# A wait on GpSimd ahead of the issue of the compression weights and constants

## The edit

One wait is added ahead of the two calls at step 3 of GpSimd: it goes on only when `ready` is at least 1. GpSimd has no wait before step 3 otherwise, and its order of transfers stays as it is.

```diff
         if n == 10:
             pool.dma_start(c.pages[:, :], io["page_table"].rearrange("s (o p) -> o (s p)", o=1)).then_inc(kept, 16)
         if n == 3:
+            pool.wait_ge(ready, 1)
             tables.weights(pool)
             tables.pool_later(pool)
         if n == 0:
```

## The computation

```python
def compress_block(rows, w1, w2):
    h = jax.nn.gelu(jnp.einsum('bnjgd,jde->bnge', rows.astype(jnp.float32), w1.astype(jnp.float32)))
    return jnp.einsum('bnge,ef->bngf', h, w2.astype(jnp.float32))

def trunk_layer(x, ...):
    xn = rms_norm(x, norm1_g)
    z = xn @ w_in
    q, kv, nsa_gl, hq, hf, hi, hg, mg = jnp.split(z, SPLIT_IDX, axis=-1)
    q = rms_norm(q.reshape(B, L, NSA_HEADS, HEAD_DIM), q_norm_g)
    kv = kv.reshape(B, L, 6, NSA_KV_HEADS, HEAD_DIM)
    new_kv = jnp.stack([kv[:, :, 0], kv[:, :, 1], rms_norm(kv[:, :, 2], k_norm_g[1]), kv[:, :, 3]], axis=2)
    new_win = jnp.stack([rms_norm(kv[:, :, 4], k_norm_g[2]), kv[:, :, 5]], axis=2)
    ...
    o_nsa = nsa_attention(q, gates, ..., phi_k_w1, phi_k_w2, phi_v_w1, phi_v_w2)
    ...
    x = x + (jax.nn.sigmoid(ga) * y_a + jax.nn.sigmoid(gb) * y_b) @ w_o
    xn2 = rms_norm(x, norm2_g)
    ...
    x = x + (jax.nn.silu(c) * (xn2 @ w_up)) @ w_down
    return x, new_kv, new_win_state, S_new, ext[:, -(CONV_W - 1):]
```

## Where the time went without the edit

| what | value |
|---|---|
| time, median of 3 runs | 2083.81 us (2081.81 to 2091.86) |
| the profiled execution's own time | 2082.97 us |
| span of the profiled execution | 2081.3 us |
| PE busy | 1952.8 us (94%) |
| PEld busy | 1762.3 us (85%) |
| DVE busy | 878.3 us (42%) |
| ACT busy | 583.2 us (28%) |
| POOL busy | 155.2 us (7%) |
| mean granted clock of TensorE | 0.961 |

### One profiled run, no edit

How to read it: one execution, slowest core, us unless ns; L and a number is a source line. 1 busy time by engine, 2 the same in 40 slices (tenths; PEclk the granted TensorE clock), 3 DMA queues, 4 the chain that set the end, 5 groups by cost and what they waited for, 6 DMA issues and landing times. The chain is left out here.

```text
span 2081.3 us, 38167 instructions
## 1 busy us (share of the span) xinstructions
PE 1952.8 (94%) x15620; PEld 1762.3 (85%) x15620; DVE 878.3 (42%) x1690; ACT 583.2 (28%) x1192; POOL 155.2 (7%) x214
## 2 busy tenths in 40 slices
PE   5899979999986899879999999999999999999997
PEld 4668756676663889769999999999999999999997
DVE  6233025666613276623223334644244424442454
ACT  5133135666502134322212222221111111121121
POOL 4000001100030142410000000000000000000000
PEclk8899958999998899998999999999999999999999
DMA  7431544000065311123221122111111111111112
GB/s 237 67 68 61 224 122 120 9 2 2 2 213 215 104 34 35 44 57 99 76 77 48 36 82 82 51 40 41 51 50 50 38 53 41 50 38 53 51 30 94
DMA packets 164842, 148.15 MB, mean 71 GB/s; under 512 B 7746, under 2 KB 152083, under 8 KB 163651
## 3 DMA queue, kind: packets, MB, share of 16 engines
q1 hardware_dynamic: 153636, 124.82, 20.0%
q0 software_dynamic: 6208, 17.67, 3.4%
q10 hardware_dynamic: 4864, 3.79, 0.7%
HBM read 120.54 MB, written 29.99 MB: 72 GB/s over the span
## 5 line engine op out<-in xcount | busy, mean ns | idle before, releaser
L247 PE MATMUL psum<-xgl,t_wh 128*128 128x344 f32 x1056 | 338.2, 320 | 0.0
L246 PE MATMUL psum<-xgh,t_wh 128*128 128x344 f32 x1056 | 338.0, 320 | 0.0
L248 PE MATMUL psum<-xgh,t_wl 128*128 128x344 f32 x1056 | 337.3, 319 | 0.0
L247 PEld LDWEIGHTS psum<-xgl,t_wh 128*128 128x128 f32 x1056 | 198.6, 188 | 0.1
L248 PEld LDWEIGHTS psum<-xgh,t_wl 128*128 128x128 f32 x1056 | 198.4, 188 | 0.0
L246 PEld LDWEIGHTS psum<-xgh,t_wh 128*128 128x128 f32 x1056 | 198.2, 188 | 0.1
L248 PE MATMUL psum<-hh,t_wl 128*128 128x344 f32 x528 | 169.0, 320 | 0.0
L246 PE MATMUL psum<-hh,t_wh 128*128 128x344 f32 x528 | 168.9, 320 | 0.0
L247 PE MATMUL psum<-hl,t_wh 128*128 128x344 f32 x528 | 168.8, 320 | 0.0
L466 ACT ACTIVATE t_wh<-t_raw 128x1024 fp32r<-128x1024 f32 x75 | 79.2, 1056 | 206.0 <-PE psum L248 206.0
L518 DVE TENSOR_TENSOR t_wl<-t_raw,t_wh 128x1024 fp32r<-128x1024 f32 x100 | 122.0, 1220 | 34.3 <-ACT t_wh L466 29.2
(11 more groups left out here) (430 smaller groups left out, 3815.7 us busy)
## 6 DMA issues: line engine op xcount, KB each, us to landing
t_raw<-in_w_gate SPq DMA_DIRECT2D x22, 512.0 KB, 3.8
t_raw<-in_w_up SPq DMA_DIRECT2D x22, 512.0 KB, 3.8
t_raw<-in_w_down SPq DMA_DIRECT2D x24, 384.0 KB, 3.5
cmp_pages<-in_cache_kv SPq DMA_DIRECT2D x64, 128.0 KB, 2.2
t_raw<-in_w_in SPq DMA_DIRECT2D x16, 512.0 KB, 4.2
raw_n<-in_w_in SPq DMA_DIRECT2D x24, 256.0 KB, 3.7
r_raw<-in_w_in SPq DMA_DIRECT2D x12, 512.0 KB, 4.0
xh_copy<-xh SPq DMA_DIRECT2D x1, 4128.0 KB, 13.0
```

The lines of the kernel that those rows point to most:

```text
L246: pe.matmul(out, wh, xh, start=(first and k == 0), stop=False)
L247: pe.matmul(out, wh, xl, start=False, stop=False)
L248: mm = pe.matmul(out, wl, xh, start=False, stop=(last and k == n - 1))
```

## Forecast, written ahead of the run

PE was taken to wait for transfers at the first token tile and to be the limit behind it. Gains of 11.8 us and 1.5 us gave about minus 13.3 us, so 2070.5 us, with a range of 2065 to 2076.

## Measured

New time over old: 0.993, so faster.

| what | before | after |
|---|---|---|
| time, median of 11 runs each, taken together | 2091.86 us | 2078.53 us |
| lowest run | 2081.81 us | 2068.37 us |
| the profiled execution's own time | 2082.97 us | 2070.88 us |
| span of the profiled execution | 2081.3 us | 2069.2 us |
| mean granted clock of TensorE, profiled execution | 0.961 | 0.965 |

The ratio of after to before is 0.993, with a 95% interval of 0.9908 to 0.9952: the kernel is faster by about 0.7%, or 10.0 to 19.2 us of 2091.86 us. The executions of either kernel fall into two groups some 10 us apart (before about 2083 and 2093 us, after about 2070 and 2080 us), so the median of a few runs depends on which group they met, and one execution of the kernel after lies far off both, at 2737.75 us with a granted clock of 0.645, which the ratio leaves out and without which the median after is 2075.01 us.

The account below looks back on a forecast made before the run.

Parts of the forecast that it names:

- The last slice at 48 to 49 us: First token tile: slices three to seven come in two short rounds, about 2.9 us plus 1 us per further slice.
- The first tile at 51.4 us: First token tile: 24 products at 0.45 us, PE's low-clock pace, end at about 51.4 against 63.2, gaining 11.8 us.
- 1.5 us for an earlier full clock: No place named: a shorter idle time of PE may bring the full clock sooner, adding 1.5 us of gain.
- The claim that TensorE stays the limit behind the first tile: Behind the moved transfers: PE stays the limit, so the gain of 11.8 us lasts to the end.
- the forecast 13.3 us: Whole kernel: the summed change in time, about minus 13.3 us.
- The moved transfers find empty DMA engines: Where the moved transfers fall, PE is busy 14.0 of 14 us, DMA engines stand at 0.00, and nothing waits.
- The feared collision with the second column tile's slices: Moved transfers and table strip run into the second tile's weight loads, costing about 13 us: 2085 us; no separate chance given.
- The predicted time, 2070.5 us: Whole kernel: 2070.5 us, range 2065 to 2076; chance of over 0.5% faster 0.73, within 0.5% 0.22, slower 0.05.

## Review

### Why the direction and the gain were right and the time was wrong

**The cause of the gain.** With 2.1 MB of compression weights issued by GpSimd beside them, the slices of projection weights took 7.7 us to land in the median, and 2.8 us once these weights were issued after the first tile. ScalarE's last slice came 11.07 us earlier (60.10 to 49.03 us) and TensorE's first finished tile 11.75 us earlier. With the weights alone moved the kernel took 0.9935 of the time before, with the constants alone moved 1.0001: it is the weights. The Trainium skill's page "DMA: Bandwidth & Descriptors", section "Issuing engines are not separate DMA queues", says that transfers run on the same 16 DMA engines and interleave, whichever engine started them; the two landing times agree. Whether it is the DMA engines' turns or the memory behind them that the two streams share was not taken apart.

**The last slice at 48 to 49 us: right.** Two rounds of three buffers, with one landing of 2.9 us each and 1 us for every further slice, were to give this. It came at 49.03 us, with slices that landed in 2.8 us.

**The first tile at 51.4 us, because TensorE would run at the low clock: right number, wrong reason.** The first tile was squared at 51.44 us. But TensorE ran at full clock from 44.62 us on (products 0.23 us apart, where the low clock has 0.43), and the later slices made it wait 0.5 to 0.9 us each. Transfers and the split, not the low clock, still set that end, and the number met it by luck.

**1.5 us for an earlier full clock: too small, and the end did not keep what it really gave.** The next two token tiles gave 3.4 us more (the lead grew from 11.75 to 15.21 us), since they ran at 1.00, where the kernel before had half clock up to 66.80 us and 0.83 over 66 to 80 us. Then 3.3 us were lost at the second column tile, 1.1 of them in a longer wait for its slices and 2.2 while TensorE ran at half clock behind that wait. The claim that TensorE stays the limit behind the first tile, so that the gain lasts to the end, skipped this second place where TensorE waits, for 4.96 of 20 us in the kernel before and 5.57 after. The kernel before kept its full clock there, so what made it fall after the change stays open. At the end 12.1 us were left in the traces, near the forecast 13.3 us because the errors cancelled, which is luck.

**The moved transfers find empty DMA engines: right.** From 54 to 80 us TensorE is busy without a gap, and the weights are in long before they are first read, at 259 us. The feared collision with the second column tile's slices did not come from them: with the weights alone moved, that tile kept its full clock and its 6.65 us, against 6.67 us before. The table strip behind them went out 28.7 us ahead of that tile's first rounding in both kernels (84.88 and 113.55 us before, 69.67 and 98.36 us after).

**The predicted time, 2070.5 us in 2065 to 2076 us: wrong, by its base.** 13.3 us were taken off 2083.81 us, a median of three runs. Over 11 runs, taken beside the kernel after, the kernel before has 2091.86 us and the kernel after 2078.53 us: 13.3 us less, outside the range (without the one execution of 2737.75 us the median after is 2075.01 us, just inside it). The base term was off by 8 us, and the range had no room for it. Two of the three runs had fallen in the quicker of two groups, near 2083 us, and 7 of the 11 in the other, near 2093 us; 25 further runs of the kernel before, 12 of them near 2095 us, have a median of 2085.78 us, so it is chance into which group a median falls. Within a group the gain is about 13 us (2083 to 2070 us) or 14 us (2093.5 to 2079.5 us). The groups go with the clock: of the 25 runs, the 13 up to 2085.78 us have a mean granted clock of 0.960 or more, the 12 from 2090.84 us on 0.957 or less.

Much of that spread lies far from the change. The run with the weights alone moved was 14.0 us ahead of the kernel before at the last product of the recurrence's queries with its states (866.9 us against 880.9) and only 3.5 us ahead at the first product of the attention's output projection (945.1 against 948.6). Its stretches between, and then those of the kernel after (length, busy PE, PEld, DVE, ACT, POOL, granted clock, DMA share, GB/s):

```profile
890.00:895.00 5.00, 5.00 (x21) 5.00 (x21) 1.28 (x1) 1.45 (x2) 0.00 (x0) 0.50 0.00 0
895.00:900.00 5.00, 5.00 (x21) 5.00 (x22) 0.00 (x0) 0.00 (x0) 0.00 (x0) 0.50 0.00 0
...
905.00:915.00 10.00, 10.00 (x41) 10.00 (x40) 0.00 (x0) 0.34 (x1) 0.00 (x0) 0.50 0.00 0
```
```profile
890.00:895.00 5.00, 5.00 (x22) 5.00 (x22) 1.29 (x1) 1.94 (x2) 0.00 (x0) 0.53 0.00 0
895.00:900.00 5.00, 5.00 (x42) 5.00 (x40) 0.51 (x1) 0.46 (x1) 0.00 (x0) 1.00 0.01 3
...
905.00:915.00 10.00, 9.03 (x59) 8.75 (x57) 1.47 (x3) 2.01 (x6) 1.85 (x2) 1.00 0.00 0
```

Both enter at half clock, 1.2 of 2.4 GHz, and keep TensorE busy; one gets the full clock at 895 us, the other not before 915 us. The run with half of the weights moved also had 0.50 from 900 to 920 us. That this accounts for every slower execution was not shown, since only these traces were taken.

### What to carry to other kernels

A bulk load that nobody needs soon should not be issued beside loads that TensorE is waiting for, from whichever queue: look for a stretch in which TensorE is busy and the DMA engines stand idle, and let the load wait for an event there. Follow the lead of the new kernel instruction by instruction past the change, above all over the next place where TensorE waits, since a lead won by the clock can be lost by it again. A forecast in microseconds needs the spread of its base: here three runs of the kernel before were 8 us below the median of eleven.

### What was not expected of the hardware

- Reading the same weights in runs of 8 KB instead of 256 bytes left their landing at 9.7 and 14.5 us (9.3 and 14.3 before) and the last slice at 61.77 us (60.10 before). The records show the short rows in packets of 4 KB already. The Trainium skill's page "DMA: Bandwidth & Descriptors", section "Specifications", states 512 B as the smallest transfer for full rate. By that rule, if each row counts as a transfer, the long rows would have landed sooner; in this stretch, with two queues at work, the landing times show no such gain.
- TensorE, busy without a gap from 890 to 915 us, stayed at 0.50 of its clock in one execution and rose at 895 us in another of nearly the same program. Over that place the lead of the first over the kernel before fell from 14.0 to 3.5 us, that of the second from 13.5 to 12.2 us.
